# A hybrid decoder layer on one core: pooled quarter projected ahead of the queries, pooling during the query tiles, two attention units among the last query tiles

## Chip, cores and metric

The kernel runs on one core of a Trainium2 chip. The metric is the device time in microseconds (us) of one execution; lower is better.

## What is computed

One decoder layer over 1024 tokens of width 1024, in float32, with two parallel token mixers and a sparse expert network behind them:

```python
h = rmsnorm(x, norm1_g)
proj = h @ w_in + b_in            # [q 1024 | k 128 | v 128 | u_pool 512 | g_attn 1024 | g_pool 1024]
q, k = partial_rope(q), partial_rope(k)
y_attn = sliding_window_gqa(q, k, v, sinks) @ w_attn_br      # 16 heads, 2 kv heads, window 128
y_pool = multiscale_causal_pool(u_pool, pool_w, pool_scale) @ w_pool_br   # windows 2, 4, 8, 16
x = x + (sigmoid(g_attn) * y_attn + sigmoid(g_pool) * y_pool) @ w_out
x = x + moe_top4_of_32(rmsnorm(x, norm2_g))
return rmsnorm(x, normf_g)
```

The pooling takes, for each of four groups of 128 channels, the mean over the last 2, 4, 8 or 16 tokens minus the token itself, and multiplies the result with a 128x128 matrix `pool_w`. Partial rope rotates the first 16 of each head's 64 channels.

## The kernel before

The program is `mixer` (everything up to and with the router), then `experts`. Only `mixer` changes. It handles the tokens in two halves of 512 (`hf` 0 and 1), one after the other, with channels on the partitions. Each engine has its own program, written by hand in order; they meet only at semaphores. Float32 products are done in three passes with weights and data split into a high and a low part (`three_pass`): ACT makes the high part of a weight slot (`hi_part`, L445), DVE the low part (`lo_part`, L450). A slot is 128x2048 numbers, and there are two of them in turn, so slot s+2 can be split when slot s has been used.

In each half the stages are:

1. **Projection tiles.** TensorE (PE) runs over `TILES`: k0, k1, v, q0 to q7, u0 to u3, 15 tiles of 24 matmuls (L667 to L669), two tiles to a slot. ACT evacuates each tile (L529). For a k or q tile ACT then issues four small DMAs (`move_pairs`, L488 and L489), one tile later, that bring the partner rows for the rotation into a pair buffer. DVE rotates the tile (L1026 to L1028) two tiles later, ahead of that tile's `lo_part`. In the loop of ACT and DVE the slot after the next is split behind every second tile.
2. **Attention.** 32 units of two heads and 128 queries. For unit n PE forms the scores (L730), DVE masks them and finds the maximum (L1051), ACT takes the exponential (L560), DVE inverts the sum (L1061), POOL scales the probabilities (L884), PE transposes them (L741), ACT copies them (L568), PE multiplies with v (L753) and DVE copies the result (L1066). Engines run units staggered: PE does scores of n, transposes of n-3, values of n-4. ACT refills the sink column between (`put_sinks`, L548).
3. **Pooling** goes on POOL as 22 steps (L873 to L878), one behind each of the first 22 scalings of stage 2. It needs the u tiles. Behind the 32 units PE multiplies the pooled groups with `pool_w` (L759), ACT and DVE split the products (L573, L1074), and only then does PE start the gate products.
4. **Gates, branches, output**, then the residual, the second norm and, in the second half, the router's choice for the first half (`ranks`, `place`), whose table entries POOL scatters by 16 indirect DMAs (L906).

What sets the order around the change is the code itself: the wait of a later row on an engine's queue holds all behind it.

## Time and profile before

| | us |
|---|---|
| median of three runs | 2257.78 (2257.45 to 2258.13) |
| the profiled execution | 2258.78 |
| its span | 2257.1 |
| PE busy | 2128.1 (94%) |
| DVE busy | 1498.8 (66%) |
| ACT busy | 1239.9 (55%) |
| POOL busy | 589.4 (26%) |

The mixer covers about the first 817 us and the experts the rest. Between the profiled execution and its span lie 1.7 us. A line of the profile gives start, duration, engine, line of the program, operation, output<-inputs, count, and in brackets how long the engine had been idle and what ended that.

### The profile page before, as it was taken

To read this page: it belongs to the slowest core of one execution; us is meant where nothing else is said; L and a number is where in the kernel's file an instruction comes from. 1 tells how busy PE (TensorE), PEld (TensorE's weight loads), DVE (VectorE), ACT (ScalarE), POOL (GpSimd) and SP (SyncE) were. 2 spreads that over 40 slices of the span, in tenths; PEclk is the share of its full clock that TensorE was granted. 3 is DMA by queue.
4 is the path that set the end of the run, shared out by engine and by line. 5 is a ranking of instruction groups with operands and counts; after the bars stand their busy time and mean duration, and the time that the engine had idled before them with its cause. 6 is when DMAs were issued, how large, how long until landed. Compare 5 with 4: busy or idle time off the path is not lost.

```text
span 2257.1 us, 34705 instructions
## 1 busy us (share of the span) xinstructions
PE 2128.1 (94%) x12245; PEld 1628.7 (72%) x12246; DVE 1498.8 (66%) x1542; ACT 1239.9 (55%) x1415; POOL 589.4 (26%) x584
## 2 busy tenths in 40 slices
PE   5989999998999869999999999999999999999993
PEld 4856888765888537777777777777777777777772
DVE  4554337565334447897767777777888977888973
ACT  3275225347223225775655656666677756767754
POOL 1071000067000142333322223222333333333231
PEclk8999999999999859999999999999999999999996
DMA  8311335420234068999888888888999998999975
GB/s 247 101 31 33 98 107 191 138 71 1 71 94 151 38 245 292 382 370 309 304 291 281 301 304 302 292 290 309 336 376 366 369 311 302 336 323 342 377 265 172
DMA packets 226133, 537.29 MB, mean 238 GB/s; under 512 B 27913, under 2 KB 104874, under 8 KB 226010
## 3 DMA queue, kind: packets, MB, share of 16 engines
q1 hardware_dynamic: 199578, 482.36, 59.7%
q0 software_dynamic: 24784, 52.25, 9.1%
q10 hardware_dynamic: 1712, 1.90, 0.3%
q8 instruction: 36, 0.59, 0.1%
q14 instruction: 23, 0.19, 0.0%
HBM read 496.22 MB, written 38.92 MB: 237 GB/s over the span
## 4 chain that ended last, share of the span: by engine, by line
PE 54%; issue 3%; DVE 3%; ACT 2%; DMA 2%; SPq 0%; ACTq 0%; DVEq 0%; POOLq 0%
PE banks L1532 28%; PE banks L1537 14%; PE banks L1550 7%; PE banks L1515 2%; DVE w_lo_e L1408 2%; ACT w_hi_e L1270 2%; PE banks L1543 1%; PE banks L1520 1%; PE banks L1555 1%; DMA raw_e<-in_w_up 1%; DVE a_lo L1419 1%; DVE raw_e L1500 0%; DMA raw_e<-x_rows 0%; DMA x_rows<-y,entries 0%; DMA x_rows<-glu,entries 0%
## 5 line engine op out<-in xcount | busy, mean ns | idle before, releaser
L1408 DVE TENSOR_TENSOR w_lo_e<-raw_e,w_hi_e 128x2048 fp32r<-128x2048 f32 x384 | 872.6, 2290 | 238.1 <-ACT w_hi_e L1270 238.1
L1270 ACT ACTIVATE w_hi_e<-raw_e 128x2048 fp32r<-128x2048 f32 x384 | 727.5, 1910 | 94.0 <-PE banks L1537 92.6
L1532 PE MATMUL banks<-w_hi_e,x_hi 128*128 128x512 f32 x1024 | 334.3, 408 | 2.3 <-ACT w_hi_e L1270 2.3
L1532 PE MATMUL banks<-w_hi_e,x_lo 128*128 128x512 f32 x1024 | 322.7, 396 | 0.0
L1537 PE MATMUL banks<-w_lo_e,x_hi 128*128 128x512 f32 x1024 | 282.1, 397 | 1.3
L450 DVE TENSOR_TENSOR w_lo_m<-raw_m,w_hi_m 128x2048 fp32r<-128x2048 f32 (+2 forms) x56 | 117.6, 2100 | 230.9 <-ACT w_hi_m L445 230.6
L1537 PEld LDWEIGHTS banks<-w_lo_e,x_hi 128*128 128x128 f32 x1024 | 192.2, 189 | 51.9 <-DVE w_lo_e L1408 8.3
L1532 PEld LDWEIGHTS banks<-w_hi_e,x_lo 128*128 128x128 f32 x1024 | 194.2, 190 | 45.4
L1532 PEld LDWEIGHTS banks<-w_hi_e,x_hi 128*128 128x128 f32 x1024 | 184.4, 190 | 48.6 <-ACT w_hi_e L1270 8.3
L667 PE MATMUL banks<-h_hi,w_hi_m 128*128 128x512 f32 x496 | 195.7, 395 | 18.0 <-DMA bias_rows<-in_pool_scale 12.4
L668 PE MATMUL banks<-h_lo,w_hi_m 128*128 128x512 f32 x496 | 194.3, 392 | 0.0
L669 PE MATMUL banks<-h_hi,w_lo_m 128*128 128x512 f32 x496 | 194.3, 392 | 0.0
L1532 PE MATMUL banks<-w_hi_e,a_hi 128*128 128x512 f32 x512 | 170.1, 413 | 0.0
L445 ACT ACTIVATE w_hi_m<-raw_m 128x2048 fp32r<-128x2048 f32 (+2 forms) x56 | 98.6, 1761 | 118.6 <-PE banks L669 110.8
L1532 PE MATMUL banks<-w_hi_e,a_lo 128*128 128x512 f32 x512 | 161.7, 397 | 0.0
L1720 POOL DMA_INDIRECT x_rows<-y_s,entries x32 | 81.5, 2546 | 294.4 <-DMA x_rows<-y,entries 294.4
L1537 PE MATMUL banks<-w_lo_e,a_hi 128*128 128x512 f32 x512 | 140.8, 397 | 0.0
L1274 ACT ACTIVATE x_hi<-banks 128x512 fp32r<-128x512 f32 x66 | 39.5, 599 | 154.3 <-PE banks L1515 154.3
L667 PEld LDWEIGHTS banks<-h_hi,w_hi_m 128*128 128x128 f32 x496 | 93.8, 189 | 40.4 <-DMA bias_rows<-in_pool_scale 12.7
L1532 PEld LDWEIGHTS banks<-w_hi_e,a_lo 128*128 128x128 f32 x512 | 97.0, 190 | 22.9
L1537 PEld LDWEIGHTS banks<-w_lo_e,a_hi 128*128 128x128 f32 x512 | 96.9, 189 | 23.0
L1550 PE MATMUL banks<-raw_e,xt_s 128*32 128x256 f32 x1920 | 109.8, 381 | 0.0
(271 smaller groups left out, 3094.3 us busy)
## 6 DMA issues: line engine op xcount, KB each, us to landing
raw_e<-in_w_up SPq DMA_DIRECT2D x256, 1024.0 KB, 10.2
raw_e<-in_w_down SPq DMA_DIRECT2D x128, 1024.0 KB, 11.8
raw_m<-in_w_in SPq DMA_DIRECT2D x34, 512.0 KB, 5.4
raw_m<-in_w_in SPq DMA_DIRECT2D x12, 1024.0 KB, 5.6
raw_m<-in_w_attn_br SPq DMA_DIRECT2D x16, 512.0 KB, 4.1
raw_m<-in_w_out SPq DMA_DIRECT2D x8, 1024.0 KB, 4.9
xs<-in_x SPq DMA_DIRECT2D x12, 512.0 KB, 6.8
raw_m<-in_w_pool_br SPq DMA_DIRECT2D x16, 256.0 KB, 4.5
```

Of the source, the lines that this page charges most:

```text
L445: nc.scalar.activation(w_hi[:, s % SPLIT, 0:n], raw[:, s % RAW, 0:n], ACT.Copy).then_inc(hi_done, 1)
L450: nc.vector.tensor_tensor(w_lo[:, s % SPLIT, 0:n], raw[:, s % RAW, 0:n], w_hi[:, s % SPLIT, 0:n].bitcast(F32), ALU.subtract).then_inc(lo_d ...
L667: nc.tensor.matmul(to, whi, mhi, start=first and i == 0, stop=False)
L668: nc.tensor.matmul(to, whi, mlo, start=False, stop=False)
L669: ins = nc.tensor.matmul(to, wlo, mhi, start=False, stop=last and i == n - 1)
L1270: nc.scalar.activation(w_hi[:, h, :], raw[:, r, :], ACT.Copy).then_inc(hi_done, 1)
L1408: nc.vector.tensor_tensor(w_lo[:, h, :], raw[:, r, :], w_hi[:, h, :].bitcast(F32), ALU.subtract).then_inc(lo_done, 1)
L1515: ins = nc.tensor.transpose(ps[:, T_BANK, P * i:P * i + P], rows[:, P * kt:P * kt + P], ident[:])
L1532: nc.tensor.matmul(ps[:, bank + c, :], m[:, 2 * s + i, :], whi[:, i, 512 * c:512 * c + 512], start=s == 0 and i == 0 and which == 0, stop= ...
L1537: ins = nc.tensor.matmul(ps[:, bank + c, :], m_hi[:, 2 * s + i, :], wlo[:, i, 512 * c:512 * c + 512], start=False, stop=s == PH_SLOTS - 1 ...
L1550: ins = nc.tensor.matmul(ps[SIDE * q:SIDE * q + SIDE, S_BANK, c0:c0 + QUAD], held[:, kt % 2, SIDE * (kt // 2):SIDE * (kt // 2) + SIDE], w[ ...
L1720: pool.indirect_dma_start(x2_quads, bass.IndirectOffsetOnAxis(ap=entries[:, 0, 3:4].bitcast(U32), axis=0), y_s[:], None, compute_op=ALU.ad ...
```

## The change

The u tiles are projected ahead of the q tiles. POOL does all its 22 pooling steps in one run, as soon as u3 is evacuated, and signals `hist_done` behind them; the scalings of the units follow. The 16 indirect DMAs of the first half's table move behind the units of the second half, and the copy `entry_of` to the end of a half. The pooling's work buffer `win` moves from `gate` (which also holds the pair buffers) to `xs`. Ahead of tile q6 PE waits for `hist_done`, forms the scores of unit 0 and two pool products; ahead of q7 the scores of unit 1 and the other two. ACT and DVE do their part of these units and split the pool products at the same places, in their tile loops. Tiles q6 and q7 go to banks 2 and 3. The rotations of q6 and q7 move into the unit loop of DVE. The split of slot `GATE0 + 1` moves from the end of the tiles to the end of the units.

```diff
-TILES = ["k0", "k1", "v"] + [f"q{i}" for i in range(8)] + [f"u{i}" for i in range(4)]
+TILES = ["k0", "k1", "v"] + [f"u{i}" for i in range(4)] + [f"q{i}" for i in range(8)]
-    win = [wide[:, 0:HIST + HALF], wide[:, HIST + HALF:2 * (HIST + HALF)]]
+    win = [xs[:, i, 0:HIST + HALF] for i in range(2)]
+    EARLY = NPE - 2
+    MIX_BANK = (6, 7)
...
@@ ACT, tile loop
-                if ti == slot_last[s]:
+                if ti == slot_last[s] and s + 2 <= GATE0:
                     hi_part(act, hf, s + 2)
+                if ti == EARLY - 1:
+                    put_sinks(hf, 0)
+                    put_sinks(hf, 1)
+                if EARLY - 1 <= ti <= EARLY:
+                    unit = ti - EARLY + 1
+                    attend(hf, unit)
+                    mixed_hi(hf, 2 * unit)
+                    mixed_hi(hf, 2 * unit + 1)
                 if ti - 1 in ROPED:
                     move_pairs(hf, ROPED.index(ti - 1))
...
+            move_pairs(hf, len(ROPED) - 1)
+            for n in range(2, UNITS + 3):
+                attend(hf, n)
+                if n == UNITS:
+                    hi_part(act, hf, GATE0 + 1)
...
@@ PE, tile loop, ahead of a tile
+                if ti >= EARLY:
+                    unit = ti - EARLY
+                    if unit == 0:
+                        pe.wait_ge(v_evac, hf + 1)
+                        pe.wait_ge(hist_done, hf + 1)
+                        if hf:
+                            pe.wait_ge(dest_done, 1)
+                    else:
+                        pe.wait_ge(proj_evac, hf * NPE + EARLY)
+                        pe.wait_ge(mix_evac, hf * NG + 2)
+                    score(hf, unit)
+                    mix(2 * unit)
+                    mix(2 * unit + 1)
...
-            pe.wait_ge(hist_done, hf + 1)
-            for g in range(NG):
-                nc.tensor.matmul(ps[:, (0, 1, 4, 5)[g], :], pool_mix[:, g, :], pooled[:, g, :], start=True, stop=True).then_inc(mix_ready, 1)
-            pe.wait_ge(mix_evac, hf * NG + NG)
-            pe.wait_ge(o_evac, hf * UNITS + UNITS)
+            pe.wait_ge(max_done, hf * UNITS + UNITS)
...
@@ POOL
-            pool.wait_ge(proj_evac, hf * NPE + NPE)
-            pool.wait_ge(rope_done, hf * len(ROPED) + len(ROPED))
+            pool.wait_ge(proj_evac, hf * NPE + U_END)
             pool.wait_ge(merged_done, hf * KT)
...
-            steps = pooling()
+            for _ in pooling():
+                pass
+            nc.gpsimd.tensor_copy(u[:, :, 0:HIST], u[:, :, HALF:HALF + HIST]).then_inc(hist_done, 1)
             for m in range(UNITS):
...
-                next(steps, None)
+            if hf:
+                put_entries(0)
...
@@ DVE, tile loop
                 if ti - 2 in ROPED:
+                    rotate(hf, ROPED.index(ti - 2))
                 s = tile_slot[ti]
-                if ti == slot_last[s]:
+                if ti == slot_last[s] and s + 2 <= GATE0:
                     lo_part(dve, hf, s + 2)
+                if EARLY - 1 <= ti <= EARLY:
+                    unit = ti - EARLY + 1
+                    mask_unit(hf, unit)
+                    if unit:
+                        invert(hf, unit - 1)
+                    mixed_lo(hf, 2 * unit)
+                    mixed_lo(hf, 2 * unit + 1)
...
+            for n in range(2, UNITS + 4):
                 if n < UNITS:
+                    mask_unit(hf, n)
+                if n <= UNITS:
+                    invert(hf, n - 1)
+                if n in (3, 4):
+                    rotate(hf, len(ROPED) + n - 5)
```

`attend(n)` is ACT's part of a unit (exponential of n, copy of the transposes of n-3, sinks of n+1), `mask_unit` and `invert` are DVE's, `mixed_hi` and `mixed_lo` the two splits of a pool product.

What moves, first on POOL, from the start of the first half's work on (the row with `rden` is the scaling of one unit; before):

```order
L884 TENSOR_TENSOR rows<-rows,rden 128x2x256
L873 TENSOR_TENSOR gate<-u 128x527
L884 TENSOR_TENSOR rows<-rows,rden 128x2x256
L875 TENSOR_SCALAR pooled<-gate 128x512
L884 TENSOR_TENSOR rows<-rows,rden 128x2x256
L876 TENSOR_TENSOR pooled<-pooled,fix 128x16
```

The same place in the changed program, at the end of the pooling:

```order
L915 TENSOR_TENSOR xs<-xs 128x513
L917 TENSOR_SCALAR pooled<-xs 128x512
L918 TENSOR_TENSOR pooled<-pooled,fix 128x16
L920 TENSOR_TENSOR pooled<-pooled,u 128x512
L925 COPY u<-u 128x4x16
L929 TENSOR_TENSOR rows<-rows,rden 128x2x256 x32
```

The pooling no longer stands between the scalings; all of it stands ahead of the first one.

On ACT, from the evacuation of the third-last tile to the first exponentials (before; here the last tiles are u tiles):

```order
L529 ACTIVATE u<-banks,bias 128x512
L445 ACTIVATE w_hi_m<-raw_m 128x2048
L529 ACTIVATE u<-banks,bias 128x512 x2
L445 ACTIVATE w_hi_m<-raw_m 128x1536
L548 ACTIVATE rows<-neg_sinks 128x2
L548 ACTIVATE odd_scores<-neg_sinks 128x2
L560 ACT_TABLE_LOAD
L560 ACTIVATE rows,prob_sum<-rows,negmax 128x257 x2
```

And now, from the split behind tile q5 to the evacuation of q6 (the rows with `negmax` are the exponential of unit 0, L542 splits two pool products, L495 and L496 are the four DMAs that move the pairs of q4):

```order
L452 ACTIVATE w_hi_m<-raw_m 128x2048
L518 ACTIVATE rows<-neg_sinks 128x2
L518 ACTIVATE odd_scores<-neg_sinks 128x2
L528 ACT_TABLE_LOAD
L528 ACTIVATE rows,prob_sum<-rows,negmax 128x257 x2
L542 ACTIVATE pooled_hi<-banks,bias 128x512 x2
L495 DMA gate<-q 8x512
L496 DMA gate<-q 8x512
L495 DMA gate<-q 8x512
L496 DMA gate<-q 8x512
L567 ACTIVATE q<-banks,bias 128x512
```

The moves of a tile's pairs now stand behind an exponential; after the last tile eight more such DMAs (q6 and q7) stand ahead of the exponential of unit 2.

On DVE, from the split behind q5 to the scores of unit 1 (L1010 masks a unit, L1025 splits pool products, L998 to L1000 rotate q4; now):

```order
L457 TENSOR_TENSOR w_lo_m<-raw_m,w_hi_m 128x2048
L1010 ISA rows,negmax<-banks,masks,neg_sinks 128x256
L1010 ISA negmax 128x1
L1010 ISA rows,negmax<-banks,masks,neg_sinks 128x256
L1010 ISA negmax 128x1
L1025 SCALAR_TENSOR_TENSOR pooled_lo<-banks,bias,pooled_hi 128x512 x2
L998 TENSOR_TENSOR gate<-gate,sin 128x512
L999 TENSOR_TENSOR q<-q,cos 128x512
L1000 TENSOR_TENSOR q<-q,gate 128x512
L1010 ISA odd_scores,negmax<-banks,masks,neg_sinks 128x256
```

Before, all rotations stood ahead of the first L1051; now a rotation stands between the masks of unit 0 and unit 1, another between 1 and 2, and two more behind 3 and 4.

## Rows read from the trace of the kernel before

**Rows 1.** Timeline, last q and first u tiles, half 0: start, us, engine.
```profile
100.44 0.69 ACT L529 ACTIVATE u<-banks,bias 128x512 f32<-128x512 f32 x1 [2.94 <-PE banks L669]
100.50 0.63 ACTq L488 DMA_DIRECT2D gate<-q  x1
...
102.48 0.63 ACTq L489 DMA_DIRECT2D gate<-q  x1
105.69 0.69 DVE L1026 TENSOR_TENSOR gate<-gate,sin 128x512 f32<-128x512 f32 x1 [3.88 <-DMA gate<-q]
105.88 0.69 ACT L529 ACTIVATE u<-banks,bias 128x512 f32<-128x512 f32 x1 [4.75 <-PE banks L669]
...
106.47 1.91 ACT L445 ACTIVATE w_hi_m<-raw_m 128x2048 fp32r<-128x2048 f32 x1
...
108.47 2.29 DVE L450 TENSOR_TENSOR w_lo_m<-raw_m,w_hi_m 128x2048 fp32r<-128x2048 f32 x1 [0.76 <-ACT w_hi_m L445]
```

**Rows 2.** Timeline of ACT in half 1, behind four issues.
```profile
418.81 0.63 ACTq L489 DMA_DIRECT2D gate<-k  x1
419.49 0.60 ACT L504 ACTIVATE pos_i<-banks 128x512 f32<-128x512 f32 x1 [0.41 <-issue]
```

**Rows 3.** Timeline of the first attention units, half 0.
```profile
117.59 1.14 PE L730 MATMUL banks<-k,q 64*128 64x256 f32 x8 [0.87 <-ACT u L529]
...
118.85 1.76 DVE L450 TENSOR_TENSOR w_lo_m<-raw_m,w_hi_m 128x1536 fp32r<-128x1536 f32 x1 [8.08 <-ACT w_hi_m L445]
...
120.52 0.48 DVE L1051 CUSTOM_DVE_ANT_0 rows<-banks,masks,neg_sinks 128x256 f32<-128x256 f32 x1
...
121.45 0.51 ACT L560 ACTIVATE rows<-rows,negmax 128x257 f32<-128x257 f32 x1 [1.15 <-DVE negmax L1051]
```

**Rows 4.** Timeline of ACT: exponentials of units 24, 26 and 31.
```profile
169.84 0.51 ACT L560 ACTIVATE rows<-rows,negmax 128x257 f32<-128x257 f32 x1 [1.02 <-DVE negmax L1051]
...
173.75 0.51 ACT L560 ACTIVATE rows<-rows,negmax 128x257 f32<-128x257 f32 x1 [0.42 <-DVE negmax L1051]
...
183.37 0.51 ACT L560 ACTIVATE rows<-odd_scores,negmax 128x257 f32<-128x257 f32 x1
```

**Rows 5.** Timeline between the last unit and the first gate product.
```profile
188.71 3.70 PE L759 MATMUL banks<-pooled,pool_mix 128*128 128x512 f32 x8
...
190.67 3.31 DVE L1074 SCALAR_TENSOR_TENSOR pooled_lo<-banks,bias,pooled_hi 128x512 fp32r<-128x512 f32 x4 [1.01 <-ACT pooled_hi L573]
...
194.04 0.50 PE L667 MATMUL banks<-h_hi,w_hi_m 128*128 128x512 f32 x1 [1.63 <-DVE pooled_lo L1074]
```

**Rows 6.** Timeline of POOL: scaling 0, pooling step 0, scalings 22 and 23.
```profile
122.92 1.04 POOL L884 TENSOR_TENSOR rows<-rows,rden 128x512 f32<-128x512 f32 x1 [91.41 <-DVE rden L1061]
123.92 1.06 POOL L873 TENSOR_TENSOR gate<-u 128x527 f32<-128x527 f32 x1
...
169.53 2.03 POOL L884 TENSOR_TENSOR rows<-rows,rden 128x512 f32<-128x512 f32 x2
```

**Rows 7.** Timelines: small POOL instructions alone, and beside DVE.
```profile
31.30 0.21 POOL L860 COPY entry_of<-rows_of 128x32 int32<-128x32 int32 x1 [23.20 <-issue]
...
488.77 1.76 DVE L450 TENSOR_TENSOR w_lo_m<-raw_m,w_hi_m 128x1536 fp32r<-128x1536 f32 x1 [8.08 <-ACT w_hi_m L445]
489.04 1.57 POOL L860 COPY entry_of<-rows_of 128x32 int32<-128x32 int32 x1 [1.20 <-DMA slot_entries<-entry_of,dest]
...
1628.25 6.70 DVE L1408 TENSOR_TENSOR w_lo_e<-raw_e,w_hi_e 128x2048 fp32r<-128x2048 f32 x3 [0.67 <-ACT w_hi_e L1270]
1628.37 4.42 POOL L1692 TENSOR_SCALAR entries<-entries,quarter 128x1 int32<-128x1 int32 x1 [5.55 <-DMA entries<-slot_entries]
```

**Rows 8.** Windows of 1 us, PE: busy, then granted clock, DMA, GB/s.
```profile
122.00:123.00 1.00, 0.90 (x6) 0.69 0.69 199
...
129.00:130.00 1.00, 1.00 (x10) 0.90 0.00 0
```

**Rows 9.** Windows: the attention of half 0, all engines.
```profile
116.56:188.71 72.15, 62.43 (x514) 38.23 (x513) 42.05 (x192) 56.92 (x195) 55.30 (x55) 0.95 0.04 12
```

More of the change, by code:

```diff
@@ L519, in _ @@
                 if name == "v":
[L520 removed]
+                    nc.scalar.activation(v_t, ps[:, proj_bank(ti), :], ACT.Copy).then_inc(proj_evac, 1)
                 else:
@@ L670, in three_pass, with score, mix @@
             return ins
+        def score(hf, n):
+            b, p = divmod(n, HEADS // 2)
+            if n >= 2:
+                pe.wait_ge(max_done, hf * UNITS + n - 1)
+            if b == 0:
+                pe.wait_ge(rope_done, hf * len(ROPED) + p + 3)
+            for hh in range(2):
+                at = slice(64 * hh, 64 * hh + 64)
+                ins = nc.tensor.matmul(ps[:, (4, 0)[n % 2] + hh, 0:256], q[at, p, P * b:P * b + P],
+                                       k[at, p // 4, P * b:P * b + 2 * P], start=True, stop=True)
+            ins.then_inc(scored, 1)
+        def mix(g):
+            nc.tensor.matmul(ps[:, MIX_BANK[g % 2], :], pool_mix[:, g, :], pooled[:, g, :], start=True, stop=True).then_inc(mix_ready, 1)
         def ranks(hf):
@@ L902, in _ @@
                 pool.iota(x_base, pattern=[[ITEM, ROUNDS - 1], [SLOTS_PER_EXPERT, E]], base=ITEM, channel_multiplier=0, allow_small_or_imprecise_dtypes=True).then_inc(ready_const, 1)
-            pool.wait_ge(dest_done, hf + 1)
-            for t in range(TT):
-                for c in range(TOPK):
-                    pool.indirect_dma_start(slot_dram, bass.IndirectOffsetOnAxis(ap=dest[:, t, c:c + 1].bitcast(U32), axis=0),
-                                            entry_of[:, t, c, :], None).then_inc(scattered, 16)
+        put_entries(1)
         pool.wait_ge(scattered, 2 * 16 * TT * TOPK)
```

178 lines of the change are left out of this document (89 added, 89 removed).

## Prediction

> **What bounds the kernel now.** I read the windows of all engines first, to find the stretches of the mixer in which PE isn't full, then the timelines at both ends of them. Through the projection tiles PE runs without a gap; a tile takes 5.44 us (evacuations at 100.44 and 105.88, [rows 1]). So what the change puts beside the tiles is free only as long as it holds no tile up. In the attention PE is busy 62.4 of 72.15 us [rows 9]; POOL's part of the early units sets the pace there. From scaling 0 to scaling 22 lie 46.6 us [rows 6], 2.12 us a unit; later, without pooling steps, two units take 3.91 us by ACT's exponentials [rows 4], 1.955 each. Behind the units PE starts the pool products at 188.71, waits for the DVE split, and reaches the gate products at 194.04 [rows 5]. Half 1 has the same pattern. Everything from the gates on, and the experts, stays as it was.
>
> I count time from X = 105.70, when PE ends tile 12 (0.18 ahead of the evacuation at 105.88 [rows 1]). Tile 12 is u1 before and q5 now, at the same place of the row of 15. Before, the first gate product comes at X + 88.3. I look for that time in the changed kernel.
>
> **What the change gives.** Pooling out of the unit loop: 22 x (2.12 - 1.955) = 3.6 us. Pool products out of the end: 194.04 - 188.71 = 5.3 us. The first of these holds only if units now run at 1.955 from the start. The products and two units' scores aren't removed: 0.6 us for a unit's scores (1.14 for two [rows 3]) and 0.86 for a product (3.4 for four, the 3.70 of [rows 5] less the overlap) now stand ahead of tiles 13 and 14, 2.35 us each time. So the upside is under 9 us a half, less 4.7.
>
> **What it costs, 1: when the pooling ends.** All tiles from q6 on now wait for `hist_done`. The 22 steps took 46.6 - 22 x 1.0 (a scaling holds POOL for 1.0, 122.92 to 123.92) = 24.6 us [rows 6]; with the copy of the history 24.8. POOL may start when u3, tile 6, is evacuated: six tiles ahead of X, plus 0.9, so X - 31.7. Undisturbed it ends at X - 7.
>
> It is disturbed. A POOL copy that took 0.21 us alone took 1.57 beside a DVE subtraction of two SBUF tensors, and ended within 0.1 us of it; one that touches a single column took 4.42 beside such instructions in a row [rows 7]. The DVE instructions kept their length. So POOL gets nothing while DVE reads two SBUF tensors. Before, the pooling ran beside masks and copies from PSUM; now it runs beside weight splits (2.29 us [rows 1]) and rotations (three of 0.69, 2.05 together). Between X - 31.7 and X, DVE has the splits of slots 5, 6 and 7 and the rotations of q0, q1 and q2: 3 x 2.29 + 3 x 2.05 = 13.0 us. That leaves 18.7 for POOL, 6.1 short. Behind X come the rotation of q3 (to X + 2.05) and the split of slot 8 (X + 2.77 to 5.06, as at 108.47 [rows 1]); 0.7 us fit between. The rest ends at X + 5.06 + 5.4 = **X + 10.5**. Bounds: -7 with no hindrance; +12 if hand-offs cost too and half 1's table work adds DVE instructions.
>
> The Trainium skill (GPSIMD Engine Reference, Specifications) says that GpSimd's SBUF interfaces are shared with VectorE and contend with its instructions of two SBUF inputs. By this rule the time would lie between the first rival below (2265, should the two share evenly enough) and the forecast (2280, should POOL get nothing). The rows agree with the rule and side with the second.
>
> **2: the first two units.** PE idles from X to 10.6. After such gaps the granted clock fell to half and came back about 6.5 us after work resumed (0.69 in the window at 122, 0.90 at 129 [rows 8]). Six us at half cost 3. Scores, two products and tile q6 (0.63 + 1.72 + 5.44) so end at 10.6 + 7.8 + 3.0 = 21.4. ACT meanwhile: scores 0 at 11.8, mask 0, exponential 0 at 12.8 (0.93 after the mask's start, 120.52 to 121.45 [rows 3]), splits of products 0 and 1 when PE has them at half clock, to 15.5. Then ACT issues the four moves of q4. Four issues take 2.65 us (100.50 to 102.48 + 0.63 [rows 1]), and an instruction behind them waits (0.41 us idle "issue" [rows 2]). They end at 18.2.
>
> **3: a chain of rotations.** A rotation starts 2.6 us after the last issue (103.11 to 105.69 [rows 1]); I take 2.6, with 3.2 as the upper bound. Now each link is in order on its queue:
> - q4 landed 20.8, rotated 22.85; only then mask 1, exponential 1 at 23.7, product splits behind it, moves of q5 issued 24.9 to 27.55.
> - q5 landed 30.15, rotated 32.2. PE has ended tile q7 at 21.4 + 0.1 + 2.35 + 5.44 = 29.3. ACT issues q6 to 32.25, may issue q7 only when q5 is rotated, and ends at 34.95. Only then exponential 2, and 3 at 36.0.
> - DVE rotates q6 36.2 to 38.25 ahead of mask 4, exponential 4 at 39.1, rotates q7 39.25 to 41.3 ahead of mask 5: **exponential 5 at X + 42.5**.
>
> PE has little to do from 31 to 41, so the clock may be low again when the units run full. Two to three units at up to twice their PE time cost 0 to 1.6 us; I take 0.8.
>
> **4: the rest.** 26 units to exponential 31 at 1.955: 50.8, so 94.1. From there the last values end 5.3 us later (183.37 to 188.71 [rows 4, 5]); the split of slot 9 now stands between two of ACT's last copies (1.47 us, of which I count 0.15 as uncovered). First gate product: 94.1 + 5.5 = **X + 99.6**, against 88.3: 11.3 us later per half.
>
> **Costed at nothing.** The split of slot 9 on DVE and the splits of q: the first branch product comes 10.9 us after the gate start, these take about 8; without that cover the difference would be the loss. The 16 table DMAs of POOL behind the units of half 1: about 20 us in a stretch in which POOL had nothing to do. `entry_of` at the end of half 1: needed several us later. The weight load behind slot 9: needed two gate steps on. Bank moves: none.
>
> **Sum.** 2258.8 (the profiled execution) + 2 x 11.3 = 2281.4; that execution stands 1.0 above the median of the runs, so **2280 us**, 1.0% slower.
>
> **The rivals.**
> - *Only the rotation chain costs.* If POOL isn't held, `hist_done` is early, PE ends q7 at X + 17.2, and the chain goes: exponential 0 at 5.9 (behind the split of slot 8), q4 issued to 9.65, landed about 12.9 beside the weight load, exponential 1 at 15.8, q5 issued to 19.6, landed 22.2, exponential 2 at 27.0, exponential 5 at 34.6; 34.6 + 50.8 + 0.8 + 5.5 = 91.7 (up to 92.5), +3.7 per half: 2265. For it: no row shows a long POOL instruction under way when DVE starts. Against it: [rows 7]. It decides if `hist_done` comes by about X + 5. 0.13.
> - *Faster: units start at once.* If neither POOL nor the rotations hold anything, tile q7 ends at X + 15.6, exponential 2 comes at 16.9, exponential 31 at 16.9 + 29 x 1.955 = 73.6, the gates at 79.1, 9.2 us earlier: 2239. It needs ACT to take exponentials past its issues or DVE to mask ahead of a rotation; both queues stand in order. The kernel is faster only if exponential 5 comes before X + 88.3 - 57.1 = 31.2. 0.08, with anything in between.
> - *No net change*, landings of 2 us and the clock kept: the chain at about X + 31 to 32, no POOL hindrance. 0.06. A page of the Trainium skill (DMA: Bandwidth & Descriptors, Anatomy of one DMA) puts a DMA's fixed cost at about 2.0 us, for another path than ACT's; by it three landings would be 1.8 us shorter a half, an estimate. The row with 2.6 decides.
> - *Heavier*: DVE too must wait for a POOL instruction under way (up to 1.5 us at each rotation), splits and evacuations come late, PE stays long at half clock. Three or more us a half more: 2288 to 2296. 0.10.
> - The forecast, 2270 to 2287: 0.63.
>
> **Range.** 2263 to 2291: it takes in the first rival and half of the heavier case, and leaves out 0.08 + 0.06 + 0.05 = 0.19. The forecast's own range is 2270 to 2287 (`hist_done` 8 to 12, landings 2.4 to 3.2, clock 0 to 3 us). About 0.2%, 4.5 us, is what a measurement of this kernel can tell from no change: slower 0.86, within 0.06, faster 0.08.
>
> **What would show it.** POOL's pooling steps longer than the 1.06 to 1.5 us of before beside splits and rotations, and their end near X + 10; PE's wait ahead of tile q6 near 10 us, ended by POOL's copy of u, in both halves; half clock behind it; DVE's idle before the rotations of q4 to q7 ended by their DMA; exponentials of units 1 and 2 some 11 us apart; 1.95 us a unit from unit 6 on; the gate products without a wait. It would be wrong if the steps keep their length (then `hist_done` is early, 2265), or if units 2 to 5 pass before the moves of q6 and q7 have landed.

## The result and the profile after

The changed kernel takes 2261.06 us (median of 20), the kernel before 2257.76 (20 beside them): ratio 1.0015, interval [1.0008, 1.0022], 3.3 us slower. The interval leaves out 1, so this is a loss, though one smaller than the 0.2% named above; it is far from the 2280 forecast, and outside its range too. The profiled execution took 2262.0 us with a span of 2260.4. The busy times, as in the table before:

```profile
PE 2131.4 (94%) x12245; PEld 1627.8 (72%) x12246; DVE 1510.4 (67%) x1542; ACT 1238.6 (55%) x1415; POOL 597.7 (26%) x584
```

The work is the same; VectorE and GpSimd are 11.6 and 8.3 us busier, so instructions of theirs last longer. X below is again the end of tile 12: 104.30 in this trace (0.18 ahead of ScalarE's copy at 104.48). First the pooling, half 0, on the timeline (start, duration, engine; L915 and L918 are steps of two inputs, L917 is the scaling of one, L925 signals `hist_done`; L457 and L998 are VectorE's split and the first step of a rotation):

```profile
72.77 1.06 POOL L915 TENSOR_TENSOR xs<-u 128x527 f32<-128x527 f32 x1 [64.65 <-ACT u L567]
73.93 1.52 POOL L917 TENSOR_SCALAR pooled<-xs 128x512 f32<-128x512 f32 x1
74.37 2.34 DVE L457 TENSOR_TENSOR w_lo_m<-raw_m,w_hi_m 128x2048 fp32r<-128x2048 f32 x1 [8.52 <-ACT w_hi_m L452]
75.54 1.24 POOL L918 TENSOR_TENSOR pooled<-pooled,fix 128x16 f32<-128x16 f32 x1
...
84.93 4.12 POOL L915 TENSOR_TENSOR xs<-xs 128x525 f32<-128x525 f32 x2
85.25 2.89 DVE L457 TENSOR_TENSOR w_lo_m<-raw_m,w_hi_m 128x2048 fp32r<-128x2048 f32 x1 [8.54 <-ACT w_hi_m L452]
88.06 1.54 DVE L998 TENSOR_TENSOR gate<-gate,sin 128x512 f32<-128x512 f32 x1
...
103.23 0.58 POOL L925 COPY u<-u 128x64 f32<-128x64 f32 x1
```

It runs from X - 31.5 to X - 0.5: 31.0 us, 6.2 more than the 24.8 of the undisturbed steps, where the forecast had 42. In half 1 it ends at X - 3.2. GpSimd waits (0.22 us of work took 1.24, ending 0.07 after the split), but VectorE waits too: the split at 85.25, begun while an addition was under way, took 2.89, not 2.29, and the rotation step 1.54, not 0.69. All stretched VectorE rows of this window add up to 5.3 us. So the two engines take turns.

Then the first units. L528 is an exponential, L495 and L496 are the moves of a tile's pairs, L998 begins a rotation, L698 forms scores; the rows at 110.21, 118.81, 127.68 and 136.66 are the exponentials of units 0, 1, 2 and 5, the last row is the first gate product:

```profile
110.21 0.51 ACT L528 ACTIVATE rows<-rows,negmax 128x257 f32<-128x257 f32 x1 [1.75 <-DVE negmax L1010]
110.28 0.63 ACTq L495 DMA_DIRECT2D gate<-q  x1
...
112.26 0.63 ACTq L496 DMA_DIRECT2D gate<-q  x1
113.50 0.70 PE L698 MATMUL banks<-k,q 64*128 64x256 f32 x4 [1.04 <-issue]
115.82 0.69 DVE L998 TENSOR_TENSOR gate<-gate,sin 128x512 f32<-128x512 f32 x1 [2.42 <-DMA gate<-q]
118.81 0.51 ACT L528 ACTIVATE rows<-odd_scores,negmax 128x257 f32<-128x257 f32 x1 [5.18 <-DVE negmax L1010]
...
120.87 0.63 ACTq L496 DMA_DIRECT2D gate<-q  x1
122.86 0.69 DVE L998 TENSOR_TENSOR gate<-gate,sin 128x512 f32<-128x512 f32 x1 [0.78 <-DMA gate<-q]
126.95 0.63 ACTq L496 DMA_DIRECT2D gate<-q  x1
127.68 0.51 ACT L528 ACTIVATE rows<-rows,negmax 128x257 f32<-128x257 f32 x1 [5.38 <-DVE negmax L1010]
...
136.66 0.51 ACT L528 ACTIVATE rows<-odd_scores,negmax 128x257 f32<-128x257 f32 x1 [2.29 <-DVE negmax L1010]
...
194.83 0.50 PE L685 MATMUL banks<-h_hi,w_hi_m 128*128 128x512 f32 x1
```

PE is not held ahead of q6; the chain of rotations is there: exponentials 0, 1, 2 and 5 at X + 5.9, 14.5, 23.4 and 32.4, the gates at X + 90.5 against X + 88.3. PE has little to do from 124 to 130, and its granted clock falls to half, 1.2 GHz, from about 127 to 143 (windows of PE: busy, granted clock, DMA share, GB/s); before, it was back by 129 [rows 8]:

```profile
126.00:128.00 2.00, 1.42 (x8) 0.61 0.13 25
128.00:130.00 2.00, 0.24 (x2) 0.50 0.04 8
...
140.00:142.00 2.00, 2.00 (x12) 0.50 0.00 0
```

In half 1 X is 476.38, and the same chain starts later (484.38 is the exponential of unit 0, 502.92 that of unit 2):

```profile
475.16 0.63 ACTq L496 DMA_DIRECT2D gate<-q  x1
479.18 0.69 DVE L998 TENSOR_TENSOR gate<-gate,sin 128x512 f32<-128x512 f32 x1 [1.84 <-DMA gate<-q]
481.24 2.29 DVE L457 TENSOR_TENSOR w_lo_m<-raw_m,w_hi_m 128x2048 fp32r<-128x2048 f32 x1
484.38 0.51 ACT L528 ACTIVATE rows<-rows,negmax 128x257 f32<-128x257 f32 x1 [5.14 <-DVE negmax L1010]
487.65 0.70 PE L698 MATMUL banks<-k,q 64*128 64x256 f32 x4 [3.11 <-issue]
...
502.92 0.51 ACT L528 ACTIVATE rows<-rows,negmax 128x257 f32<-128x257 f32 x1 [4.80 <-issue]
...
570.17 0.50 PE L685 MATMUL banks<-h_hi,w_hi_m 128*128 128x512 f32 x1
```

q3 is rotated at X + 2.8 (half 0: X + 0.2), since the last of its moves was issued at X - 1.2 (half 0: X - 3.2) and landed 3.4 us later, beside a weight load; the split behind it and exponential 0 (X + 8.0) follow 2.1 us later than in half 0, PE waits 3.1 us ahead of unit 1, exponential 2 comes at X + 26.5, and the gates at X + 93.8.

So a gate product is 2.2 and 5.5 us later against X, 7.7 together, while the span grew by 3.3. The rest lies in stretches whose work did not change: X of half 0 came 1.4 us sooner than before; between the second gates and SyncE's first load for the experts 0.7 less; and from that load (rows of after, then of before) to the end of the span 2.2 less, 1440.7 against 1442.9.

```profile
819.74 0.80 SPq L1278 DMA_DIRECT2D raw_e<-in_b_up  x2
```

```profile
814.25 0.81 SPq L1217 DMA_DIRECT2D raw_e<-in_b_up  x2
```

In the traces of the experiments below (e6 and e8 aside) this last stretch lay between 1441.7 and 1444.1, and X of half 0 between 104.3 and 106.2. One trace is therefore not good to more than about 2 us in its whole time, and I read the experiments by positions against X first. The gates' position has a loose part of its own, 2.1 us of half clock (see e7), so the table gives exponential 5 beside it.

### The profile page after: what moved, and what is told of

The parts are those of the page before. It is cut to its first block, busy times and chain, and to the rows that moved or that the text cites. A ratio compares the mean times of both kernels' runs of the same rounds, so it can differ in the third digit from the quotient of the medians.

```text
span 2260.4 us, 34672 instructions
## 1 busy us (share of the span) xinstructions
PE 2131.4 (94%) x12245; PEld 1627.8 (72%) x12246; DVE 1510.4 (67%) x1542; ACT 1238.6 (55%) x1415; POOL 597.7 (26%) x584
## 4 chain that ended last, share of the span: by engine, by line
PE 53%; issue 3%; DVE 3%; ACT 2%; DMA 2%; SPq 0%; ACTq 0%; DVEq 0%; POOLq 0%
PE banks L1593 28%; PE banks L1598 14%; PE banks L1611 7%; PE banks L1576 2%; DVE w_lo_e L1469 2%; ACT w_hi_e L1331 2%; PE banks L1604 1%; PE banks L1581 1%; PE banks L1616 1%; DMA raw_e<-in_w_up 1%; DVE a_lo L1480 1%; DVE raw_e L1561 0%; DMA x_rows<-y,entries 0%; DMA x_rows<-glu,entries 0%; DMA x_rows<-y_s,entries 0%
## 5 line engine op out<-in xcount | busy, mean ns | idle before, releaser
L457 DVE TENSOR_TENSOR w_lo_m<-raw_m,w_hi_m 128x2048 fp32r<-128x2048 f32 (+2 forms) x56 | 118.9, 2123 | 239.4 <-ACT w_hi_m L452 239.3
L685 PE MATMUL banks<-h_hi,w_hi_m 128*128 128x512 f32 x496 | 197.0, 397 | 14.5 <-DMA bias_rows<-in_pool_scale 12.2
L1773 POOL DMA_INDIRECT x_rows<-y,entries x32 | 86.5, 2704 | 92.8 <-ACT y_s L1367 88.8
```

The lines of the kernel that those rows point to most:

```text
L457: nc.vector.tensor_tensor(w_lo[:, s % SPLIT, 0:n], raw[:, s % RAW, 0:n], w_hi[:, s % SPLIT, 0:n].bitcast(F32), ALU.subtract).then_inc(lo_d ...
L685: nc.tensor.matmul(to, whi, mhi, start=first and i == 0, stop=False)
L1773: pool.indirect_dma_start(x2_dram, bass.IndirectOffsetOnAxis(ap=entries[:, 0, 1:2].bitcast(U32), axis=0), y[:], None, compute_op=ALU.add). ...
```

## Experiments

All kernels are the changed one with the edit shown (e10 and e12 build on e9, e13 and e14 on e10), except the eighth. In their expectations X is the end of tile 12 as above; the first calls it the last tile by a slip, and counts tiles from 0. Medians, ratios to the kernel before on the same chip, and the exponential of unit 5 and the first gate product against X, each in half 0 and half 1:

| run | us | ratio, interval | exp. 5 | gates |
|---|---|---|---|---|
| before | 2257.76 |  | 24.7, 24.1 | 88.3, 88.3 |
| changed | 2261.06 | 1.0015 [1.0008, 1.0022] | 32.4, 35.5 | 90.5, 93.8 |
| e1 pooling later | 2288.02 | 1.0133 [1.0117, 1.0150] | 45.0, 45.0 | 102.5, 102.5 |
| e2 no early units | 2260.04 | 1.0006 [0.9997, 1.0016] | 32.9, 32.9 | 89.0, 89.0 |
| e3 moves first | 2259.46 | 1.0005 [0.9996, 1.0015] | 31.8, 35.2 | 90.2, 91.3 |
| e4 moves apart | 2254.08 | 0.9981 [0.9972, 0.9991] | 27.1, 31.0 | 85.1, 89.0 |
| e5 four moves on SyncE | 2252.79 | 0.9974 [0.9965, 0.9984] | 28.0, 31.7 | 84.1, 87.8 |
| e6 few pooling steps | 2276.15 | not comparable | 32.5, 32.3 | 91.3, 88.4 |
| e7 TensorE kept busy | 2259.21 | 1.0004 [0.9994, 1.0014] | 32.6, 32.6 | 88.7, 88.7 |
| e9 all moves on SyncE | 2253.85 | 0.9979 [0.9970, 0.9988] | 28.0, 31.3 | 85.7, 87.4 |
| e10 and routing sooner | 2252.43 | 0.9975 [0.9966, 0.9984] | 28.0, 28.0 | 85.6, 84.1 |
| e11 routing sooner only | 2260.82 | 1.0014 [1.0005, 1.0024] | 32.4, 32.5 | 89.6, 88.6 |
| e12 as e9, no early units | 2252.39 | 0.9976 [0.9966, 0.9985] | 29.4, 28.9 | 86.7, 85.0 |
| e13 as e10, q6 rotated sooner | 2248.24 | 0.9957 [0.9943, 0.9971] | 26.7, 26.7 | 82.8, 84.1 |
| e14 as e13, no early units | 2247.47 | 0.9955 [0.9942, 0.9969] | 26.9, 25.4 | 83.0, 81.5 |

**e1, the pooling later.**

```diff
-            pool.wait_ge(proj_evac, hf * NPE + U_END)
+            pool.wait_ge(proj_evac, hf * NPE + U_END + 2)
```

> The one edit: GpSimd may begin the pooling two projection tiles later than in the changed kernel (after the eighth tile of a half instead of the sixth), so that the pooling, 31.0 us long in the first half of the profiled changed kernel, ends about 10 us after the last tile instead of 0.5 us ahead of it. X is the end of a half's last tile. In the changed kernel the first gate product stands at X+90.5 in the first half and X+93.8 in the second. Theory A (the loss of the changed kernel is the chain of the rotations' transfers and waits; an end of the pooling up to about X+5 costs nothing, each us behind that one us and the clock): first products wait, the chain of the units moves from X+5.9 (first exponential) to about X+11, and the first gate product comes 5 to 8 us later in each half, 10 to 16 us in all: 2271 to 2277. In the second half the pooling lies beside VectorE's routing work whatever its start, so the number there may be less. Theory B (where the pooling ends does not matter, since the units wait for the rotations anyway): 2260 to 2263. Theory C, my forecast's model in full (first products at X+10.6, half clock behind them, 11.3 us per half over the kernel before): 2280.

2288.02, more than any of the three theories gave. Timeline of half 0, X = 105.60:

```profile
117.95 0.24 POOL L925 COPY u<-u 128x64 f32<-128x64 f32 x1
118.29 1.23 PE L698 MATMUL banks<-k,q 64*128 64x256 f32 x4 [12.55 <-issue]
...
208.06 0.50 PE L685 MATMUL banks<-h_hi,w_hi_m 128*128 128x512 f32 x1
```

The pooling now took 33.2 us and ended at X + 12.6; PE stood still for 12.55, and the gates came at X + 102.5, 14.2 later than before, in both halves alike. That is what steps 2 to 4 of the prediction give: they had X + 99.6 for an end at X + 10.5, so 101.7 for 12.6. The way there agrees too: exponentials 0, 2 and 5 came at X + 14.9, 36.0 and 45.0, where these steps, moved by 2.1, have 14.9, about 37 and 44.6. My own expectation here, 5 us of free room behind X and 5 to 8 us a half, was too kind. So the forecast's price for a late pooling holds; the changed kernel just does not pay it.

**e8, what holds what.** Here the kernel before gets 72 extra GpSimd instructions during the tiles of half 0 (its own time, 2314.51 in its one execution, says only that these had to end before the first scaling).

```diff
+                for _ in range(36):
+                    trial.link(nc.gpsimd.tensor_tensor(xs[:, 2, 0:512], xs[:, 0, 0:512], xs[:, 1, 0:512], ALU.add))
+                for _ in range(36):
+                    trial.link(nc.gpsimd.tensor_scalar(xs[:, 3, 0:512], xs[:, 0, 0:512], 0.5, None, ALU.mult))
```

> The kernel before, with 72 extra GpSimd instructions in the first half's tiles, where GpSimd had nothing to do: 36 additions of two SBUF tensors (128x512 numbers) and then 36 scalings of one, each behind the last. VectorE's splits there took 2.29 us and its rotation steps 0.69 every time. Theory A (instructions of two SBUF inputs shut each other out by turns, whoever comes second waits for what is under way; one input does not matter): beside the additions splits and rotation steps are stretched by 0.3 to 1.1 us each and single additions last 2 to 3 us; beside the scalings they stay at 2.29 and 0.69. Theory B (my forecast's: GpSimd gets nothing and VectorE never waits): splits stay at 2.29 beside either. Theory C (both kinds contend): stretched beside both.

Timeline of GpSimd and VectorE, L451 being the split and L1035 a rotation step; the row at 120.38 is one of the 36 scalings:

```profile
50.72 67.66 POOL L863 TENSOR_TENSOR xs<-xs 128x512 f32<-128x512 f32 x36 [42.62 <-ACT gate L521]
63.91 3.34 DVE L451 TENSOR_TENSOR w_lo_m<-raw_m,w_hi_m 128x2048 fp32r<-128x2048 f32 x1 [2.70 <-ACT w_hi_m L446]
67.17 1.78 DVE L1035 TENSOR_TENSOR gate<-gate,sin 128x512 f32<-128x512 f32 x1
...
119.98 2.29 DVE L451 TENSOR_TENSOR w_lo_m<-raw_m,w_hi_m 128x2048 fp32r<-128x2048 f32 x1
120.38 3.24 POOL L865 TENSOR_SCALAR xs<-xs 128x512 f32<-128x512 f32 x1
...
123.82 2.10 DVE L451 TENSOR_TENSOR w_lo_m<-raw_m,w_hi_m 128x1536 fp32r<-128x1536 f32 x1 [1.55 <-ACT w_hi_m L446]
```

Beside additions every split took about 3.3 us and every rotation step 1.66 to 1.78 (the first, 1.38): 1.0 to 1.1 more, the length of one addition. Theory A holds for two inputs: each VectorE instruction lets one GpSimd instruction through, and each GpSimd instruction then waits for one of VectorE. It is half wrong for one input: the split at 119.98 beside scalings kept its 2.29, but the scaling that came while the split ran took 3.24 where its fellows took 1.49; and the smaller split at 123.82 took 2.10, where it took 1.76 alone [rows 3]. In the changed kernel too VectorE lost 0 to 0.4 us beside a scaling (splits of 2.34 and 2.58 for 2.29, a rotation step of 1.09 for 0.69), never the scaling's whole length. The Trainium skill (SBUF — State Buffer, Who interferes with whom) says that a VectorE instruction with two SBUF inputs contends with a GpSimd instruction that reads SBUF, and, of VectorE's 2-port modes, that whichever engine issues first has the shared pair for its whole instruction and the other blocks. For additions these rows agree; it would have spoken against my "POOL gets nothing". For a scaling that began first they do not: the split at 74.37, 0.44 us behind one, took 2.34.

**e2, no early units.** `attend`, `score`, `mask_unit` and `invert` of units 0 and 1 go out of the tile loops, and the loops behind them start at 0:

```diff
-                    attend(hf, unit)
...
-            for n in range(2, UNITS + 3):
+            for n in range(UNITS + 3):
```

> One part of the change undone: the two attention units that stand among the last two projection tiles go back behind the tiles, so that all 32 units follow one another there; the pooled quarter stays ahead of the queries, the pooling stays early and the pool products stay among the last two tiles, and the rotations of the last two queries are done at the fourth and fifth unit. Theory A (units 0 and 1 wait out the rotations of the third and fourth query and the in-order queues of ScalarE and VectorE, so that taking them early gives next to nothing): within 2 us of the changed kernel either way, 2259 to 2263. Theory B (the early units give back what the pool products cost, about 2 us of pace each per half): 2265 to 2270. Theory C (the early units themselves are the loss, since each half has a stall of TensorE at them and half clock behind it): 2252 to 2257, at or under the kernel before.

Theory A: 2260.04, and a gate product at X + 89.0 in both halves, 1.5 and 4.8 us sooner than with early units. Of that 2.1 us in each half are the clock (see e7): exponential 5 comes 0.5 us later than with early units in half 0 and 2.6 sooner in half 1. Here too q3 is rotated late in half 1 (X + 2.7), but without early units that costs nothing.

**e3 and e4, the order on ScalarE.** e3 puts `move_pairs` ahead of `attend`; e4 besides puts those of q6 and q7 behind units 2 and 3, and their rotations one unit later:

```diff
-            move_pairs(hf, len(ROPED) - 1)
             for n in range(2, UNITS + 3):
                 attend(hf, n)
+                if n in (2, 3):
+                    move_pairs(hf, len(ROPED) + n - 4)
...
-                if n in (3, 4):
-                    rotate(hf, len(ROPED) + n - 5)
+                if n in (4, 5):
+                    rotate(hf, len(ROPED) + n - 6)
```

> One edit of order on ScalarE: in each projection tile the four transfers that move a query's pairs for its rotation are issued ahead of the attention unit's exponentials and of the pool products' evacuation, instead of behind them. In the changed kernel ScalarE issued the fifth query's transfers from 118.89 to 121.50, behind the second unit's exponentials at 118.81, and the sixth's behind these. Theory A (the chain of issue, landing and rotation sets the first units): the fourth and fifth query's rotations come about 2.4 us and the third unit's exponentials about 1 us earlier, first gate product 1 to 2 us earlier in each half: 2257 to 2260. Theory B (the issues run beside the exponentials already, so that order on ScalarE changes nothing): 2260.5 to 2262. Theory C (the transfers wait for the copy of the query by ScalarE and now hold the exponentials back): 2262 to 2266.

> The order of the third run, and besides it the transfers of the last two queries are issued not in a row behind the last tile but behind the third and the fourth unit's exponentials, with their rotations one unit later on VectorE. Eight issues of 0.66 us each stand between the second and the third unit's exponentials in the changed kernel (118.89 to 127.58, exponentials at 118.81 and 127.68). Theory A: that gap of 8.9 us shrinks to about 4.5, first gate product about 4 to 5 us earlier in each half than in the changed kernel (at X+86 in the first): 2251 to 2255, faster than both kernels. Theory B (the gap is set by something else, the split of the weights or the clock): 2259 to 2262. Theory C (the seventh and eighth query's rotation now come late for the units that read them, the units that follow stand): 2262 to 2268.

e3 brought exponential 1 from X + 14.5 to 12.0 but exponential 2 only from 23.4 to 22.8, as eight issues in a row still stood ahead of it: 2259.46, a gain that the overlapping intervals of the table can't hold against noise. The 2.5 us by which its half 1 gained at the gates are all but 0.3 the clock. e4, half 0 (X = 104.53; units 2, 3 and 5, the gates):

```profile
123.51 0.51 ACT L528 ACTIVATE rows<-rows,negmax 128x257 f32<-128x257 f32 x1 [0.98 <-DVE negmax L1011]
126.30 0.51 ACT L528 ACTIVATE rows<-odd_scores,negmax 128x257 f32<-128x257 f32 x1 [1.59 <-DVE negmax L1011]
131.58 0.51 ACT L528 ACTIVATE rows<-odd_scores,negmax 128x257 f32<-128x257 f32 x1 [0.65 <-DVE negmax L1011]
...
189.58 0.50 PE L686 MATMUL banks<-h_hi,w_hi_m 128*128 128x512 f32 x1
```

Unit 2 at X + 19.0, unit 5 at 27.1, and 5.4 us gained at the gates. 2254.08: theory A, and faster than both kernels. The issues' place was the loss: 3.8 of the 5.1 us that half 0 gains on e3 stand already at exponential 2, ahead of both moved rotations. The rest e4 does not divide between issues and rotations.

**e5 and e9, the moves on SyncE.** e5 issues those of q4 to q7 there, each as soon as its tile is copied, e9 those of all queries:

```diff
             for s in range(MIX_SLOTS):
+                if s in (GATE0 + 3, GATE0 + 4):
+                    move_pairs(sp, hf, s - GATE0 + 3)
+                if s == GATE0 + 5:
+                    move_pairs(sp, hf, 8)
+                    move_pairs(sp, hf, 9)
```

> The changed kernel with one part moved: the sixteen transfers that bring the pairs of the last four queries (q4 to q7) are issued by SyncE, between its weight loads, each query's as soon as ScalarE has evacuated its tile, and not by ScalarE behind its units. X is the end of the thirteenth tile (q5), as ahead. Theory A (the issues and landings in ScalarE's and VectorE's order are what holds units 1 and 2): the second unit's exponential comes at about X+9.5 (changed kernel X+14.5), the third's at about X+17 (X+23.4), the sixth's at about X+24.5 to 28 (X+32.4), the first gate product at about X+82 to 85 (X+90.5), and in the second half 6 to 9 us earlier than in the changed kernel too: 2243 to 2250, faster than both kernels. Theory B (the first units are limited by the masks, the product splits and the clock, whoever issues): as in the fourth run, 2252 to 2256. Theory C (SyncE issues them behind weight loads that fill its queue, so that they land later than now): 2260 to 2268.

> The fifth run's idea for all eight queries: SyncE issues the pairs' transfers of q0 to q7 between its weight loads, ScalarE only those of k0 and k1. The fifth run measured 2252.8 us, first gate products at X+84.1 and X+87.8; in its second half ScalarE's copy of q4 stood at 466.85, 7.1 us behind that of q3, since the issues ahead of it waited for late rotations. Theory A (that hold is part of what makes the second half worse than the first): the second half's first exponential comes 1 to 2 us earlier than X+8.0 and the first gate product at about X+85 to 86, 2250 to 2252. Theory B (the hold costs nothing, VectorE's rotations alone are late): 2252 to 2254. Theory C (SyncE, held by a rotation, issues the weight loads of slots 11 and 12 late): 2255 to 2262.

e5, half 0 (X = 104.76), exponentials of units 1, 2 and 5:

```profile
116.76 0.51 ACT L532 ACTIVATE rows<-odd_scores,negmax 128x257 f32<-128x257 f32 x1 [3.10 <-DVE negmax L1013]
...
123.76 0.51 ACT L532 ACTIVATE rows<-rows,negmax 128x257 f32<-128x257 f32 x1 [0.98 <-DVE negmax L1013]
...
132.75 0.51 ACT L532 ACTIVATE rows<-odd_scores,negmax 128x257 f32<-128x257 f32 x1 [2.29 <-DVE negmax L1013]
```

The gates came at X + 84.1 and 87.8, 6.4 and 6.0 sooner than in the changed kernel, as theory A had it; the time, 2252.79, stayed above its 2243 to 2250 and in the range of theory B, within noise of e4's. Against e4 SyncE brings about 1 us a half at the gates. Units 1 and 2 came 2.5 and 2 us later than I had worked out, and in half 1 exponential 0 still at X + 7.9. e9 was no better (2253.85, half 1 at X + 87.4): theory B, ScalarE's hold is not what makes half 1 worse.

**e6, e10, e11, what makes half 1 worse.** e6 leaves out 18 of the 22 pooling steps; e11 sets one number, and e10 does so on top of e9:

```diff
-ROUTE_AT = 5
+ROUTE_AT = 4
```

> The changed kernel with 18 of the 22 pooling steps of each half left out (the running sums, the edge correction and the subtraction; the four scalings of one input remain, so that the pooled quarter is not computed). GpSimd then has no instruction of two inputs beside VectorE's splits and rotations. Theory A (their contention costs about 3 us, all of it in the second half, where the routing work and three stretched rotations put VectorE behind, so that the fourth query's rotation and the split of the ninth slot come late; in the first half it costs nothing): 2257 to 2258.5, first exponentials of the second half at X+6 instead of X+8, first gate product there about X+91. Theory B (the second half's stall is made by the routing work and the landing of transfers alone): 2260 to 2262. Theory C (the contention costs in both halves): 2252 to 2256.

> The ninth run's kernel, and the router's work for the first half (choice, weights, table positions; about 10 us of small VectorE instructions in the second half's tiles) one tile earlier, so that it ends before the rotations of the queries begin. Theory A (in the second half VectorE falls behind because routing work, rotations and pooling meet): 2 to 3 us less than the ninth run, all of it in the second half: 2247 to 2250. Theory B (VectorE has caught up by then anyway): no difference, within 1 us of the ninth run. Theory C (the logits aren't there a tile earlier, and VectorE, waiting for them, holds a weight split up): 2 to 5 us more than the ninth run.

> The changed kernel with that last edit alone: the routing work one tile earlier, everything else as it was. In the changed kernel's second half the rotation of q3 began at X+2.8 and the split of the ninth slot at X+4.9, against X+0.2 and X+2.8 in the first half, the first gate product stood at X+93.8 against X+90.5. Theory A (routing work beside pooling and rotations makes the difference of 3.3 us): 2257.5 to 2259.5. Theory B (the difference comes from the landing of q3's transfers beside a weight load, whatever VectorE has done before): 2260.5 to 2261.5. Theory C (a wait for the logits): 2262 to 2266.

In e6 the router gets other numbers, so the experts' work and the whole time (2276.15) say nothing; the mixer can be read. Exponential 0 and the gates of half 1, first e6 (X = 479.04), then e11 (X = 478.66):

```profile
484.95 0.51 ACT L528 ACTIVATE rows<-rows,negmax 128x257 f32<-128x257 f32 x1 [3.05 <-DVE negmax L1011]
...
567.46 0.50 PE L685 MATMUL banks<-h_hi,w_hi_m 128*128 128x512 f32 x1
```

```profile
484.68 0.51 ACT L528 ACTIVATE rows<-rows,negmax 128x257 f32<-128x257 f32 x1 [3.17 <-DVE negmax L1010]
...
567.30 0.50 PE L685 MATMUL banks<-h_hi,w_hi_m 128*128 128x512 f32 x1
```

Either edit alone brings exponential 0 of half 1 to X + 5.9 or 6.0 and the gates to X + 88.4 or 88.6, 5 us sooner, while half 0 stays at 89.6 to 91.3. Of the 5 us 3.0 to 3.2 stand at exponential 5, and the rest is the clock: windows of PE, the changed kernel, then e11:

```profile
510.00:512.00 2.00, 2.00 (x13) 0.50 0.00 0
```

```profile
510.00:512.00 2.00, 0.74 (x6) 1.00 0.00 0
```

What pooling and routing do together is to make q3's moves late: the last of them is issued at X - 1.2 in half 1 of the changed kernel, of e2 to e5, e7, e9 and e12, which have neither edit, and at X - 3.2 with either edit alone. Whether the late issue costs, its landing decides: seven of these eight traces rotate q3 at X + 2.4 to 3.0, waiting for the transfer, but e7, with the same issue, at X + 1.0, and its exponential 0 came at X + 6.2:

```profile
477.99 0.69 DVE L1003 TENSOR_TENSOR gate<-gate,sin 128x512 f32<-128x512 f32 x1
```

e10 shows the same on e9: exponential 5 of half 1 from X + 31.3 to 28.0, the gates from 87.4 to 84.1, and none of it the clock. In the whole time it is not shown: e11's 2260.82 is the changed kernel's within noise and stands in the range of theory B, and e10 is 1.4 us below e9 with intervals that overlap. Why three to five microseconds in the trace leave nothing in e11's median stays open.

**e7, the clock.** PE forms scores of units 2 to 5 several times over:

```diff
+                for _ in range({2: 6, 3: 2, 4: 3, 5: 3}.get(n, 0)):
+                    score(hf, n, last=False)
```

> The changed kernel with PE kept at work in the gaps of the first units: the scores of unit 2 are formed seven times instead of once, those of units 3, 4 and 5 three, four and four times, into the same banks with the same values; a unit's scores take about 0.6 us. In the changed kernel PE was busy 1.4 of 4 us at 124 to 128 and the granted clock stood at half (1.2 GHz) from 126.3 to 143.3. Theory A (half clock behind the gap costs units 5 to 9 about 3 us a half: their exponentials came at 136.7, 138.4, 141.6, 144.7, 146.5, where later ones come 1.95 apart): with the clock kept, 2255 to 2258. Theory B (the other engines set the pace there, so that the clock costs nothing): 2260 to 2262. Theory C (the extra products delay scores, transposes and masks): 2263 to 2268.

Windows of PE as above:

```profile
126.00:128.00 2.00, 2.00 (x20) 1.00 0.11 24
...
130.00:132.00 2.00, 0.40 (x7) 1.00 0.00 0
...
138.00:140.00 2.00, 0.67 (x10) 1.00 0.00 0
```

The clock stayed at 2.4 GHz throughout. From exponential 5 to the gates there were 56.1 us instead of 58.2: the half clock costs 2.1 us a half. The other runs bear this out. Nine kernels keep the changed kernel's order of rotations in the unit loop (changed, e2, e3, e5, e6, e9 to e12); in the ten of their halves in which the clock was back at 2.4 GHz within 1 us behind exponential 5 this stretch is 56.1 to 56.2 us, in the eight in which half clock reached further it is 57.3 to 58.8. In the changed kernel half clock reached further in both halves, in e2 in none. In the whole time e7 shows less: 2259.21, 1.9 us less, which misses theory A's range, and its interval overlaps the changed kernel's. One of its ten executions took 7432.67 us, for a reason that nothing here shows.

**e12, e13, e14, what early units are worth.** e12 is e9 without them. e13 is e10 with

```diff
+                if n == 2:
+                    rotate(hf, len(ROPED) - 2)
...
-                if n in (3, 4):
-                    rotate(hf, len(ROPED) + n - 5)
+                if n == 4:
+                    rotate(hf, len(ROPED) - 1)
```

and e14 is e13 without early units.

> The ninth run's kernel without the two early units (all 32 follow one another behind the tiles, as in the second run). With the chain of transfers out of the way this prices the early units themselves. Theory A (they gain nothing even so: the first exponential then comes at about X+16.5, the last 31 x 1.955 = 60.6 us later at about X+77, the first gate product at about X+83, where the fifth run had X+84.1 with early units): within 2 us of the ninth run either way. Theory B (two units fewer behind the tiles are worth two paces, 3.9 us a half, once nothing holds them): 5 to 8 us slower than the ninth run.

> The tenth run's kernel (two early units), with the rotation of q6 on VectorE ahead of the mask of the third unit, not behind the mask of the fourth. In the fifth, ninth and tenth run the third and fourth unit's exponentials came at X+19.0 and about X+20.2, the fifth's and sixth's only at about X+24 and X+28.0, each behind a rotation of 2.05 us that a scaling stretched to 2.9; VectorE had stood idle ahead of the third unit's scores. Theory A (this order is what is left of the loss at the early units): the sixth exponential at about X+25.5, the first gate product at about X+82 to 83.5 in both halves, 2248 to 2250.5. Theory B (half clock or the rotation of q7 takes its place): within 1.5 us of the tenth run's 2252.4. Theory C (the transfers of q6 land behind X+17, so that the third unit's mask now waits for them): 2253 to 2257.

> The same without the two early units: SyncE's transfers, the routing work one tile earlier, the rotation of q6 ahead of the mask of unit 0, that of q7 at the fifth unit, and all 32 units behind the tiles. The twelfth run (no routing edit, both rotations at the fourth and fifth unit) gave X+86.7 and X+85.0 for the first gate products and 2252.4. Theory A (early units gain nothing in any of these orders): within 1.5 us of the thirteenth run. Theory B (with every hold gone they gain their two paces): 4 to 8 us slower than the thirteenth. Theory C (they still cost): 2 us or more faster than the thirteenth.

e12 2252.39 against e9's 2253.85; e13 2248.24, 4.2 less than e10; e14 2247.47, the lowest median, 0.45% under the kernel before and not to be told from e13. In all three pairs (changed and e2, e9 and e12, e13 and e14) the kernel without early units is as fast within the intervals. At exponential 5 early units gain 0.2 to 1.4 us in half 0 and lose 1.3 to 2.6 in half 1. e14's last row of half 1 (X = 471.04):

```profile
552.51 0.50 PE L683 MATMUL banks<-h_hi,w_hi_m 128*128 128x512 f32 x1
```

What gains is then the rest of the change (pooling out of the unit loop, pool products out of the end) once the moves, the routing work and q6's rotation are out of its way; no run puts these three edits on the kernel before, so how much they would give there is not shown.

## Why the prediction was wrong

- **Step 1, when the pooling ends: this failed.** Forecast X + 10.5, measured X - 0.5 and X - 3.2. The term was mis-sized: the whole 13.0 us of VectorE's splits and rotations were charged to GpSimd, on "POOL gets nothing"; it lost 6.2 in half 0. VectorE lost 5.3 of its own, which no term held. My reading of [rows 7] went wrong: there VectorE had begun first (488.77 before 489.04, 1628.25 before 1628.37), so they could show GpSimd waiting but not what happens when GpSimd is first. "The DVE instructions kept their length" was true of these rows and said nothing of that case. The first rival's text named what was missing and gave it 0.13. e8 shows the turns.
- **Step 2, PE's wait and the half clock behind it:** did not occur ahead of q6; e1 shows that it is priced rightly. Exponential 0 came at X + 5.9 in half 0, the first rival's figure to the digit, and at X + 8.0 in half 1, which no step had.
- **Step 3, the chain of rotations: right in kind, and in the first rival's size.** Exponentials 1, 2, 5 at X + 14.5, 23.4, 32.4 against that rival's 15.8, 27.0, 34.6. Two terms were too dear: the issues of q4 and q5 begin beside the exponential ahead of them, not behind the product splits (110.28 beside 110.21), and q5 landed in 1.36 us (120.87 + 0.63 to 122.86), not 2.6; q4 took 2.9. The Trainium skill (DMA: Bandwidth & Descriptors, Anatomy of one DMA) puts the fixed part at about 2.0 us for GpSimd's path; the landings here, of moves issued by ScalarE, lie on both sides of it. e4 and e5 show that this chain was the loss. The rival's own sum is less sure than it looks: 91.7 - 88.3 is 3.4, not the +3.7 it goes on with.
- **Step 4:** 58.2 us from exponential 5 to the gates, forecast 57.1 (50.8 + 0.8 + 5.5): the clock term was 2.1, not 0.8, by e7. Without it the forecast has 56.3 and the traces 56.1.
- **Half 1 taken as half 0:** it cost 5.5, not 2.2. The routing work was in the bound of step 1 ("table work adds DVE instructions"), not as what it is, a late rotation of q3 and a late split.
- **Costed at nothing:** these held; the gates follow the last values without a wait in both halves.
- **The sum.** The first rival gave +3.7 a half, the traces 7.7 for both. That the time rose by 3.3 only was not explained by any step, and stays open: outside the two stretches from X to the gates the changed kernel's trace has 2076.1 us, the kernel before 2080.5, and the experiments (e6 and e8 aside) 2078.4 to 2082.4.

## What to carry to other kernels

When two engines hold each other up, look for rows with either one first before calling one of them the loser, and count the loss on both. Work that stands behind small DMAs on a compute engine waits for the last issue (eight of them held exponential 2 here); spreading them among the units was worth 5.4 and 4.8 us in the two halves at the gates, a queue with slack (SyncE) about 1 more. Units pulled forward gain only if all they need is there: here they waited for the rotations of later tiles, and leaving them behind was as fast in three orders. And before a gain at a later mark is put down to an edit, look at the granted clock on the way: 2.1 us came and went with it.

## What the runs showed of the hardware

- Additions of two SBUF inputs on GpSimd and VectorE alternate instruction by instruction: 2.29 became 3.3, 0.69 became 1.66 to 1.78. A scaling of one input on GpSimd waits for a VectorE split (3.24 for 1.49) but costs VectorE only 0 to 0.4 us (splits of 2.29, 2.34 and 2.58 for 2.29, of 2.10 for 1.76).
- ScalarE's DMA issues run ahead: the first of q4's stands at 110.28, beside the exponential of 110.21, though the code has it behind two product splits.
- Four 8-row moves landed in 1.4 us on quiet queues (DMA share 0.13) and 2.9 us beside a weight load.
- Repeated scores in the gaps kept the granted clock at 1.00 where it had stood at 0.50 for about 16 us (127 to 143), behind four us (122 to 126) in which PE had been busy for 1.4; that was worth 2.1 us.
- Moves issued at the same place (X - 1.2) beside the same weight load landed in 3.4 us in the changed kernel and in at most 1.6 in e7.
